# Norm scaling moved to ScalarE, cached keys turned later, first tile's norm folded into its query copies

## The diff under test

In `front`, the multiply of each normed row by its head's scale goes from VectorE (one instruction) to ScalarE (one copy with a scale for each head: eight for q and k, four for mk and mq), and for q, k and mq it is issued one group later; the multiply by the gain, left on VectorE, follows it. The cached keys are turned, kept, lowered and stored three groups later (`CACHED_AT`), and VectorE's formula for the taps counts 1.2 instead of 1.9 us for a norm group. In `opening`, x2 is turned instead of the normed h2, VectorE multiplies the turned rows with the norm's gain (loaded with the other vectors at the start), and the row's scale is put in where the queries are copied out of PSUM.

```diff
--- before.py
+++ after.py
@@ -121,7 +121,7 @@
         return self.stack.enter_context(self.nc.sbuf_tensor(name, shape, dt, side=self.side))
 
 
-V_NORM1, V_MEMNORM, V_LNW, V_LNB, V_BDW, V_ROWS = 0, 8, 16, 20, 24, 28
+V_NORM1, V_MEMNORM, V_LNW, V_LNB, V_BDW, V_NORM2, V_ROWS = 0, 8, 16, 20, 24, 28, 36
 
 
 TILE_ROWS = [P] * NT + [SAM]
@@ -136,8 +136,9 @@
 W2_LOADED = 6
 UPPER_BY_ACT = 2
 X_RING = 2
-PE_START, PE_GROUP, PE_SHORT, CONV_START, TAP, TAKE = 113.0, 5.6, 1.6, 139.0, 1.5, 1.9
+PE_START, PE_GROUP, PE_SHORT, CONV_START, TAP, TAKE = 113.0, 5.6, 1.6, 139.0, 1.5, 1.2
 CACHED_RING = 2
+CACHED_AT = 3
 DECAY_ROWS = 4
 SCORE_ROWS = DF + DECAY_ROWS
 DECAY_STORES = 24
@@ -431,7 +432,7 @@
                         sp.dma_start(io["conv_sample"][0, 0], ends[:, 1, :]).then_inc(s_endout, 16)
                     if g.i - TURN_LAG - 1 >= 0 and groups[g.i - TURN_LAG - 1].kind == "norm":
                         store_norm_turned(groups[g.i - TURN_LAG - 1])
-                    i = g.i - first["ga"] - 1
+                    i = g.i - first["ga"] - CACHED_AT - 1
                     if 0 <= i < PAST // P:
                         store_turned(MEMS + i, scr["kT"][:, 0:DF, SEQ + i * P:SEQ + (i + 1) * P], P,
                                      scr["kT"][:, DF:2 * DF, SEQ + i * P:SEQ + (i + 1) * P])
@@ -497,7 +498,7 @@
             @block.tensor
             def _(pe):
                 pe.wait_ge(s_ident, S0 + 1)
-                pe.wait_ge(s_vec, S0 + 16 * 5)
+                pe.wait_ge(s_vec, S0 + 16 * 6)
                 pe.transpose(pC[:, 1, 0:V_ROWS], rows[0:V_ROWS, 0, 0:P], c.ident[0:V_ROWS, 0:V_ROWS]).then_inc(s_cturn, 1)
 
                 def turn_x(xi):
@@ -596,8 +597,8 @@
                         pe.wait_ge(s_xl, S0 + XS)
                     if g.i - TURN_LAG >= 0 and groups[g.i - TURN_LAG].kind == "norm":
                         turn_norm(groups[g.i - TURN_LAG])
-                    if 0 <= g.i - first["ga"] < CACHED:
-                        turn_cached(g.i - first["ga"])
+                    if 0 <= g.i - first["ga"] - CACHED_AT < CACHED:
+                        turn_cached(g.i - first["ga"] - CACHED_AT)
                     if g.i == first["f"]:
                         pe.wait_ge(s_past, S0 + 16)
                         for i in range(PAST // P):
@@ -645,6 +646,20 @@
                     if xi + 2 < XS:
                         square(xi + 2)
 
+                def scale_rows(g):
+                    m, bank, head = g.norm, g.i % NB, NORMS[g.chunk]
+                    act.wait_ge(s_ri, S0 + m + 1)
+                    if m == MEMS:
+                        act.wait_ge(s_decout, S0 + 16 * DECAY_STORES)
+                    if m >= ROW_RING:
+                        o = norm_groups[m - ROW_RING]
+                        act.wait_ge(s_turn, S0 + turn_index[o.i] + 1)
+                        act.wait_ge(s_nout[m % ROW_RING], S0 + 16 * stored(m % ROW_RING, m))
+                    for h in range(BANK // head):
+                        cols = slice(h * head, (h + 1) * head)
+                        ins = act.activation(rows[0:g.rows, m % ROW_RING, cols], pC[0:g.rows, bank, cols], ACT.Copy, scale=sums[0:g.rows, m % 2, h:h + 1])
+                    ins.then_inc(s_scaled, 1)
+
                 def take(g):
                     bank = g.i % NB
                     act.wait_ge(s_group, S0 + g.i + 1)
@@ -654,10 +669,14 @@
                         if g.i == first["q"]:
                             act.wait_ge(s_decout, S0 + 16 * DECAY_STORES)
                         act.activation(squares[0:g.rows, :], pC[0:g.rows, bank, :], ACT.Square).then_inc(s_sq, 1)
+                        if m > MEMS:
+                            scale_rows(norm_groups[m - 1])
                         act.wait_ge(s_ss, S0 + m + 1)
                         heads = BANK // NORMS[g.chunk]
                         act.activation(sums[0:g.rows, m % 2, 0:heads], sums[0:g.rows, m % 2, 0:heads], ACT.Sqrt, scale=1.0 / NORMS[g.chunk],
                                        bias=c.eps[0:g.rows, 0:1]).then_inc(s_rs, 1)
+                        if m < MEMS:
+                            scale_rows(g)
                     elif g.kind == "copy":
                         r = g.by_act
                         if r >= ROW_RING:
@@ -699,7 +718,7 @@
                                    scale=gain).then_inc(s_turnk, 1)
 
                 for at, name, n in ((V_NORM1, "norm1_w", 8), (V_MEMNORM, "mem_norm_w", 8), (V_LNW, "conv_ln_w", 4),
-                                    (V_LNB, "conv_ln_b", 4), (V_BDW, "b_dw", 4)):
+                                    (V_LNB, "conv_ln_b", 4), (V_BDW, "b_dw", 4), (V_NORM2, "norm2_w", 8)):
                     act.dma_start(rows[at:at + n, 0, 0:P], io[name][0].rearrange("(n p) -> n p", p=P)).then_inc(s_vec, 16)
                 act.dma_start(rows[0:CW, 1, :], io["w_dw"][0]).then_inc(s_dw, 16)
                 act.dma_start(rows[0:HIST, 2, :], io["cache_conv"][0, 0]).then_inc(s_dw, 16)
@@ -716,8 +735,8 @@
                     if g.i - TURN_LAG - 1 >= 0 and groups[g.i - TURN_LAG - 1].kind == "norm":
                         o = groups[g.i - TURN_LAG - 1]
                         keep_turned(turn_index[o.i], o.rows, gain_of(o))
-                    if 0 <= g.i - first["ga"] - 1 < CACHED:
-                        keep_turned(MEMS + g.i - first["ga"] - 1, P)
+                    if 0 <= g.i - first["ga"] - CACHED_AT - 1 < CACHED:
+                        keep_turned(MEMS + g.i - first["ga"] - CACHED_AT - 1, P)
                     take(g)
                     if g.i + 2 < XS:
                         upper(g.i + 2)
@@ -726,6 +745,7 @@
                             upper_w(ci, range(KC))
                     if g.chunk in ("q", "k") and g.at < KC:
                         upper_w(6 + (g.chunk == "k"), [g.at])
+                scale_rows(norm_groups[-1])
                 for g in norm_groups[-TURN_LAG - 1:]:
                     keep_turned(turn_index[g.i], g.rows, gain_of(g))
 
@@ -757,33 +777,28 @@
                     m, head = g.norm, NORMS[g.chunk]
                     H = BANK // head
                     dve.wait_ge(s_sq, S0 + m + 1)
+                    if m >= 2:
+                        dve.wait_ge(s_scaled, S0 + m - 1)
                     dve.tensor_reduce(sums[0:g.rows, m % 2, 0:H], squares[0:g.rows, :].rearrange("p (h d) -> p h d", d=head), AX, ALU.add).then_inc(s_ss, 1)
 
-                def take_rows(g):
-                    m, bank, head = g.norm, g.i % NB, NORMS[g.chunk]
-                    H = BANK // head
-                    heads = lambda ap: ap.rearrange("p (h d) -> p h d", d=head)
-                    r = rows[0:g.rows, m % ROW_RING, :]
+                def take_scales(g):
+                    m, H = g.norm, BANK // NORMS[g.chunk]
                     dve.wait_ge(s_rs, S0 + m + 1)
                     dve.reciprocal(sums[0:g.rows, m % 2, 0:H], sums[0:g.rows, m % 2, 0:H]).then_inc(s_ri, 1)
-                    dve.wait_ge(s_ri, S0 + m + 1)
-                    if m == MEMS:
-                        dve.wait_ge(s_decout, S0 + 16 * DECAY_STORES)
-                    if m >= ROW_RING:
-                        o = norm_groups[m - ROW_RING]
-                        dve.wait_ge(s_turn, S0 + turn_index[o.i] + 1)
-                        dve.wait_ge(s_nout[m % ROW_RING], S0 + 16 * stored(m % ROW_RING, m))
-                    dve.tensor_tensor(heads(r), heads(pC[0:g.rows, bank, :]), sums[0:g.rows, m % 2, 0:H].unsqueeze(2).broadcast_to([g.rows, H, head]),
-                                      ALU.mult).then_inc(s_scaled, 1)
+
+                def take_gains(g):
+                    m, head = g.norm, NORMS[g.chunk]
                     if g.chunk in gains:
+                        heads = rows[0:g.rows, m % ROW_RING, :].rearrange("p (h d) -> p h d", d=head)
                         dve.wait_ge(s_scaled, S0 + m + 1)
-                        dve.tensor_tensor(heads(r), heads(r), gains[g.chunk][0:g.rows, :].unsqueeze(1).broadcast_to([g.rows, H, head]), ALU.mult)\
+                        dve.tensor_tensor(heads, heads, gains[g.chunk][0:g.rows, :].unsqueeze(1).broadcast_to([g.rows, BANK // head, head]), ALU.mult)\
                            .then_inc(s_norm, 1)
 
                 def take(g):
                     if g.kind == "norm":
                         take_sums(g)
-                        take_rows(g)
+                        take_scales(g)
+                        take_gains(g)
                     elif g.kind == "f":
                         t0, n = SPANS[g.at]
                         dve.wait_ge(s_group, S0 + g.i + 1)
@@ -915,13 +930,16 @@
                 decay()
                 dve.wait_ge(s_group, S0 + last["mv"] + 1)
                 ends_of_conv_input(slice(0, 2))
-                for i in range(PAST // P):
-                    lower_turned(MEMS + i, P)
-                for g in groups[first["gb"]:first["gb"] + len(SPANS)]:
+                for k, g in enumerate(groups[first["gb"]:first["gb"] + len(SPANS)]):
```

(24 more changed lines are left out.)

## What the kernel has to compute

```python
def rmsnorm(x, w):
    xf = x * rsqrt(mean(x * x, axis=-1, keepdims=True) + EPS)
    return xf * w

z = rmsnorm(x, norm1) @ w_in                 # q, k, v: 8 heads x 64; forget logits; GLU input 2 x 512; mq: 4 heads x 128; gates
q, k, mq = rmsnorm(q, fox_qn), rmsnorm(k, fox_kn), rmsnorm(mq, mem_qn)      # over each head
mk = rmsnorm(mem_k_of(rmsnorm(mem, mem_norm) @ w_kv), k_norm)
a = glu[..., :512] * sigmoid(glu[..., 512:])
y = depthwise_conv(concat(hist, a), w_dw, width=31) + b_dw
...
x = x + merged @ w_out                        # three branches, gated
h = rmsnorm(x, norm2)
q = (h @ peer_w_q).reshape(B, 8, 2, 128)      # product keys: 16 best of 128 + 128, then 16 of 256
s1, s2 = q[:, :, 0] @ keys1.T, q[:, :, 1] @ keys2.T
...
x = x + sum(gate * gelu(h . u[idx]) * v[idx]) # 16 gathered experts of each of 8 heads
```

## The kernel as it stood

| | |
|---|---|
| time, median of 3 runs (lowest, highest) | 3873.49 us (3868.39, 3876.13) |
| the profiled execution's own time | 3867.71 us |
| its span | 3865.8 us |
| PE busy | 3263.1 us (84%), 9650 instructions |
| DVE busy | 2736.5 us (71%), 6256 |
| ACT busy | 1054.1 us (27%), 2509 |
| POOL busy | 2387.0 us (62%), 2340 |
| mean HBM traffic | 343 GB/s |

### One profiled run, no edit

The page is one execution under the profiler, slowest core; times in us unless marked ns, Lnnn a source line. Parts: engine busy times, 40 slices in busy tenths (PEclk is TensorE's granted clock), DMA queues, the critical chain, the costliest instruction groups (busy, mean ns, idle before and its releaser), DMA issues.

```text
span 3865.8 us, 34752 instructions
## 1 busy us (share of the span) xinstructions
PE 3263.1 (84%) x9650; PEld 1625.4 (42%) x9650; DVE 2736.5 (71%) x6256; ACT 1054.1 (27%) x2509; POOL 2387.0 (62%) x2340
## 2 busy tenths in 40 slices
PE   8899789899999868788778778877887887788787
PEld 7687455544434433333333333333333333333332
DVE  4499663377888867777777777777677777767794
ACT  5222574122432212122122212222122221212221
POOL 6221233055556567777777777777777677777775
PEclk9999899999999979999999999999999999999999
DMA  6415554598999999999999999999999999999997
GB/s 205 119 55 136 147 166 159 189 366 322 343 389 368 328 405 409 409 410 409 409 409 410 403 409 408 396 407 410 404 399 409 402 405 404 408 396 401 409 400 307
DMA packets 438956, 1327.54 MB, mean 343 GB/s; under 512 B 68122, under 2 KB 104118, under 8 KB 438767
## 3 DMA queue, kind: packets, MB, share of 16 engines
q0 software_dynamic: 313344, 1140.99, 75.1%
q1 hardware_dynamic: 116426, 164.54, 13.2%
q10 hardware_dynamic: 8997, 19.80, 1.4%
HBM read 1281.60 MB, written 43.55 MB: 343 GB/s over the span
## 4 chain that ended last, share of the span: by engine, by line
DMA 34%; PE 23%; POOL 18%; issue 7%; DVE 1%; ACT 0%; ACTq 0%; SPq 0%; DVEq 0%; POOLq 0%
DMA late_v_rows<-in_peer_v,late_expert_idx 24%; POOL late_v_rows L2328 9%; POOL late_u_rows L2318 9%; PE open_sums_ps L1754 7%; PE open_sums_ps L2445 6%; DMA late_u_rows<-in_peer_u,late_expert_idx 5%; PE open_h_T_ps L1768 4%; DMA late_u_rows<-in_peer_u,late_twin_idx 2%; PE open_q_and_scores_ps L2372 2%; DMA late_v_rows<-in_peer_v,late_twin_idx 1%; PE open_sums_ps L1694 1%; DMA open_weight_columns<-in_w_in 1%; PE open_q_and_scores_ps L1725 1%; DMA mem_T<-in_peer_w_q 1%; DMA open_weight_columns<-in_peer_w_q 0%
## 5 line engine op out<-in xcount | busy, mean ns | idle before, releaser
L2445 PE MATMUL open_sums_ps<-late_v_rows,late_diag 128*128 128x512 f32 (+1 forms) x3336 | 1680.6, 633 | 476.5 <-DMA late_v_rows<-in_peer_v,late_expert_idx 438.1
L2675 DVE CUSTOM_DVE_ANT_0 late_u_rows<-late_u_rows,open_rows_ps 128x1024 f32<-128x1024 f32 x944 | 1150.7, 1219 | 694.7 <-DMA late_u_rows<-in_peer_u,late_expert_idx 657.3
L2445 PEld LDWEIGHTS open_sums_ps<-late_v_rows,late_diag 128*128 128x128 f32 (+1 forms) x3336 | 596.4, 194 | 1440.9 <-issue 1378.3
L2328 POOL DMA_INDIRECT late_v_rows<-in_peer_v,late_expert_idx x880 | 856.6, 973 | 342.3 <-issue 204.4
L2318 POOL DMA_INDIRECT late_u_rows<-in_peer_u,late_expert_idx x880 | 844.9, 960 | 285.5 <-issue 257.4
L2497 ACT ACTIVATE late_gelu<-late_dots 128x4 f32<-128x4 f32 x236 | 48.5, 205 | 1908.6 <-DVE late_dots L2675 1908.6
L1667 POOL DMA_INDIRECT open_u_rows<-in_peer_u,late_expert_idx x115 | 162.6, 1414 | 261.9 <-DVE late_dots L2107 128.5
L2491 ACT ACTIVATE late_diag<-identity,late_weights 128x128 f32<-128x128 f32 x770 | 245.8, 386 | 2.2 <-PE open_sums_ps L2445 1.8
L483 POOL TENSOR_TENSOR front_w_lower<-front_w_raw,front_w_upper 128x512 fp32r<-128x512 f32 x62 | 94.9, 1550 | 197.1 <-ACT front_w_upper L689 196.0
L1139 POOL TENSOR_SCALAR attn_probs<-attn_probs,attn_row_scale 128x256 f32<-128x256 f32 (+2 forms) x68 | 93.2, 1376 | 191.9 <-DVE attn_row_scale L1250 191.9
L868 DVE SCALAR_TENSOR_TENSOR front_x_and_conv_y<-front_conv_input_T,front_conv_taps,front_x_and_conv_y 128x1118 f32<-128x1118 f32 x120 | 170.6, 1422 | 2.1
(11 more groups left out here) (397 smaller groups left out, 4579.5 us busy)
## 6 DMA issues: line engine op xcount, KB each, us to landing
open_weight_columns<-in_w_in SPq DMA_DIRECT2D x64, 256.0 KB, 6.0
late_u_rows<-in_peer_u,late_expert_idx POOLq DMA_INDIRECT x880, 15.8
late_v_rows<-in_peer_v,late_expert_idx POOLq DMA_INDIRECT x880, 15.8
front_w_raw<-in_w_in SPq DMA_DIRECT2D x48, 256.0 KB, 5.3
scr_m<-open_gated SPq DMA_DIRECT2D x42, 256.0 KB, 6.0
open_weight_columns<-in_peer_w_q SPq DMA_DIRECT2D x32, 256.0 KB, 6.5
open_weight_columns<-in_w_in ACTq DMA_DIRECT2D x32, 256.0 KB, 9.7
w_mem_o<-scr_m SPq DMA_DIRECT2D x14, 512.0 KB, 9.9
```

Source lines behind the costliest of these rows:

```text
L2328: pool.indirect_dma_start(v[m % V_RING][:], None, io["peer_v"][0], bass.IndirectOffsetOnAxis(ap=rows_of(m), axis=0)).then_inc(s_v[m % V_RI ...
L2445: ins = pe.matmul(acc[0:rows, h, :], diag[k % DIAGS][:, 0:rows], v[n % V_RING][:, h * BANK:(h + 1) * BANK], start=(at == (0 if t else AHEA ...
L2675: dve.tensor_tensor_reduce(u[n % U_RING][:], u[n % U_RING][:], h2_rows, 1.0, 0.0, ALU.mult, ALU.add, dots[:, n % COLS:n % COLS + 1]).then_ ...
```

## A guess before measuring

The prediction took the projection stage, with TensorE almost without pause, and the chain opening the first expert tile to set the end. Gains of 13 + 8 + 4 = 25 us gave 3849 us, range 3838 to 3861 us.

## On the chip

About level: a run takes 0.33% more time than it did.

| | before | changed |
|---|---|---|
| time, median of 9 runs (lowest, highest) | 3873.49 us (3868.39, 3876.28) | 3886.27 us (3879.10, 3891.96) |
| ratio, 95% interval | | 1.0033 (1.0023 to 1.0044) |
| the profiled execution's own time | 3867.71 us | 3888.2 us |
| its span | 3865.8 us | 3886.2 us |
| DVE busy | 2736.5 us | 2730.5 us |

A forecast was written before the change was run, and what follows sets the result against it.

The forecast's parts named there:

- The waits of 7.4 and 4.0 us in the projections: Projections: TensorE's waits for a turned cached tile's lower part and a cached memory tile's load both vanish, 11.4 us.
- The 2 us for the low clock: Projections: 2 us more gained from the low granted clock right after each idle stretch, making 13 us with the waits.
- VectorE's eight taps of 11.3 us: Projections' end: taps finish before the last group ends; the last normed tile's store, about 1 us later, sets it; 8 us.
- The opening, 4 us: Residual sum to first query matmul, 7.5 us: transposes 1.98, VectorE multiply 1.24, hand-overs 3.3 us; 4 us saved.
- The rival: Norm groups: ScalarE's late release of PSUM banks and rows costs TensorE 38 us against 25 gained; 3886 us; slower 0.04.
- slower: Whole kernel: the case of a slower time, chance 0.04, beside faster by over 0.2% 0.90 and within 0.2% 0.06.
- the sum: Whole kernel: gains of 13 us (waits and clock), 8 us (stage end) and 4 us (opening), 25 us in all.

## Looking back

### Why the prediction was wrong

The main cause of the slower time is a loop of waits through SyncE's program order in the k groups of the projections. With SyncE's two stores swapped and nothing else, the changed kernel went from 3886.27 to 3854.6 us, 31.7 us less.

The loop, one turn of it in the changed kernel (timelines of SyncE, ScalarE, GpSimd, VectorE and again SyncE; start us, us, instruction, and in brackets the idle time and what ended it):

```profile
332.62 0.34 SPq L346 DMA_DIRECT2D out_fox_k_prompt<-front_norm_rows  x1
333.00 1.25 SPq L352 DMA_DIRECT2D scr_qT<-front_turned  x2
334.30 1.27 SPq L355 DMA_DIRECT2D scr_qT<-front_turned_lower  x2
```

```profile
337.20 0.60 ACT L717 ACTIVATE front_turned<-front_turned_ps 128x512 fp32r<-128x512 f32 x1 [6.51 <-DMA scr_qT<-front_turned_lower]
337.70 0.59 ACT L671 ACTIVATE front_squares<-front_products_ps 128x512 f32<-128x512 f32 x1
338.18 1.75 ACT L660 ACTIVATE front_norm_rows<-front_products_ps,front_head_sums 128x64 f32<-128x64 f32 x8
```

```profile
340.71 1.26 POOL L484 TENSOR_TENSOR front_w_lower<-front_w_raw,front_w_upper 128x512 fp32r<-128x512 f32 x1 [8.67 <-ACT front_w_upper L708]
```

```profile
338.32 0.69 DVE L782 TENSOR_REDUCE front_head_sums<-front_squares 128x8 f32<-128x512 f32 x1 [3.02 <-ACT front_squares L671]
338.93 1.37 DVE L883 SCALAR_TENSOR_TENSOR front_x_and_conv_y<-front_conv_input_T,front_conv_taps,front_x_and_conv_y 128x1118 f32<-128x1118 f32 x1
340.22 0.68 DVE L821 TENSOR_TENSOR front_turned_lower<-front_turned_ps,front_turned 128x512 f32<-128x512 f32 x1
340.82 0.19 DVE L787 RECIPROCAL front_head_sums<-front_head_sums 128x8 f32<-128x8 f32 x1
340.93 1.59 DVE L794 TENSOR_TENSOR front_norm_rows<-front_norm_rows,front_gain_k 128x512 f32<-128x512 f32 x1
```

```profile
342.55 0.34 SPq L346 DMA_DIRECT2D out_fox_k_prompt<-front_norm_rows  x1
```

SyncE takes its stores in program order, and the store of an older turned tile stands behind the store of the key rows, which waits until they are there (332.62 us). The tile's four stores go out until 335.57 us and the last has landed at 337.20. Only then can ScalarE reuse that buffer, one of two, and keep the next turned tile; square and scaling stand behind that copy in its program, VectorE's sum, tap, lower part and gain behind the square, and SyncE stores the next key rows at 342.55 us: 9.93 us for one turn. About 0.9 us of it is the gain's multiply standing behind GpSimd: it takes 1.59 us and ends 0.55 us after GpSimd's subtraction, and 0.69 us in the kernel before. The nine groups from the second k group to the second mq group take 92.0 us, before the change 53.6 us or 5.96 us each. TensorE idles for 20.0 us of the 92.0 and works in the other 72.0, with a mean granted clock of 0.85 over the stretch; before, it worked all 53.6 us at 1.00. So the low clock stretches its work while the loop sets the pace. The Trainium skill, on the page "DMA: Bandwidth & Descriptors", section "Anatomy of one DMA — SWDGE (gpsimd) path", says that a wait on a semaphore is taken by the sequencer that issues, before dispatch; SyncE's lines agree: nothing is issued from 335.57 to 342.55 us. For GpSimd's path, it puts the fixed part of a DMA at about 2.0 us, most of it completion; on SyncE's queue here, 1.63 us pass from the end of issue (335.57 us) to ScalarE's start on the landed buffer (337.20 us).

Before the change the same edges existed, but key rows were made in their own group. By the two programs, the turn of the loop then spanned two groups, and one of about 10 us fits into their 11.9; the change made the rows one group late, so the turn had to fit into one group, and it could not. That the old loop had this slack is worked out, not measured; that the order of SyncE's stores is needed for the slowdown is what the swap shows.

Point by point:

- **The waits of 7.4 and 4.0 us in the projections, and 2 us of low clock, counted as 13 us gained.** Wrong. With the cached keys' later turning alone the first q group came 1.5 us earlier and the kernel took 3872.69 against 3873.31 us. TensorE restarted sooner, only to wait for the lower parts of the weights on GpSimd (2.2 us) and for a cached tile's load (2.4 us). The 2 us for the low clock were not gained either: the granted clock from 130 to 170 us was 0.74 in place of 0.79, and low clock that had fallen into the wait now fell on matmuls. What lead was left was gone by the last group, also without the loop: with the whole change and SyncE's stores swapped, it came 0.2 us earlier than before the change.
- **VectorE's eight taps of 11.3 us leave the end of the stage and the last turned tile's store sets it, counted as 8 us.** Right, a little high. From the last group's square to attention's first load pass 13.2 us in place of 20.1, 6.9 us less, in the changed kernel and again with the stores swapped (13.2 us), and the convolution's last store follows the last turned tile's at once. In the changed kernel the gain was overrun because the last group came 31.6 us later.
- **The opening, 4 us.** Right in mechanism, too small in size. The sum took the transposes over at 1.98 us and left the first query out. With 1.4 in place of 5.8 us of idle time ahead of them, TensorE's granted clock was 1.00 in place of 0.78 and 0.71: transposes 1.1 us, first query 3.7 in place of 5.2 us. The saving up to the first gather was 6.4 us, and the opening's part alone made the kernel 0.9970 of before (0.9959 to 0.9980), 10.4 us.
- **The rival: ScalarE's eight small copies a group, one group late, make TensorE wait 1.4 us in each of 27 groups, 3886 us.** The time agrees by luck. The rival had the lateness right, but it had ScalarE's copies for its cause and the wrong count, and "slower" was given a chance of 0.04. With the same copies and SyncE's stores swapped TensorE's waits for gained rows fell from 20.0 to 0.7 us; with the copies gone and only the lateness kept the kernel took 3894.14 us. The damage is in nine groups at 4.3 us, not in 27 at 1.4; that both products are 38 us is chance.
- **The failed step** was to put "one group late" at nothing in the sum: it stood there only in the rival, as a wait of TensorE for ScalarE. TensorE needs the rows two groups later. But SyncE waits for the same rows in program order, ahead of stores on whose landing ScalarE's next copy hangs, and this wait was in no term. Swapping the two stores gave back 31.7 us. The second failed step is the 13 us above, of which hardly anything arrived.

The parts do not simply add. The opening is worth 6 to 10 us. The later turning is worth nothing alone. Scaling by ScalarE one group late, with the taps' new formula, was not measured by itself; in this order of SyncE's stores it must cost the rest. When the stores are swapped, the whole change takes 3854.6 us, 18.7 us less than before. In its trace 7.1 us are there when attention starts, 12.2 us at the first gather, 6.4 of them from the opening, and 13.1 us at the end of the span. The medians show 5.6 us more than the span because the traced execution before was 5.6 us under its median.

### What to carry to other kernels

When a result is moved one step later in a software pipeline, list every engine that waits for it, the one that only issues stores included, and follow from each the next wait until the path closes; the loop's length must fit into the steps that it now spans. Where the busiest engines do less in the same stretch and no other comes near to being full, look for such a loop. Here its cure was the order of two stores on an engine that computes nothing. A wait that ends last is worth its length only down to the next wait behind it, so read that one too before counting the gain, and ask whether time at low clock that lies hidden in the wait will then fall on work.

### What the runs showed of the hardware

- The sum of eight ScalarE copies of 128x64 from PSUM with a scale each is 1.75 us, against 0.64 to 0.69 us for VectorE's one multiply of 128x512 with the scales spread over the heads.
- VectorE's multiply of 128x512 with both inputs in SBUF (the gain's) stood behind GpSimd's running subtraction of 128x512 in SBUF. In all 13 cases in the k groups of the changed kernel and of the one with swapped stores where GpSimd's instruction had begun 0.2 us or more earlier, the multiply ended 0.55 us after it and showed 1.01 to 1.61 us. With GpSimd idle it took 0.63 to 0.69 us. Once the two began within 0.01 us of each other (321.71 us in the changed kernel): the multiply took 0.64 us and GpSimd's instruction 1.78 in place of 1.26 us. VectorE's multiply that reads PSUM, beside the same subtractions, stayed at 0.64 us.
- In the opening, a stretch of 5.8 us without work for TensorE left the eight transposes behind it at 1.98 us, and one of 1.4 us left them at 1.11 us.
- With 11.4 us of waits replaced by 4.6 us, the first q group came 1.5 us earlier, with a granted clock of 0.74 in place of 0.79 from 130 to 170 us. In attention, the same 1224 instructions of TensorE took 280.4 us at a mean granted clock of 0.95 and 286.0 us at 0.93.
